# Expert rows passed through tables in DRAM, and a set order of the first loads, in a two-layer encoder

**Profiler page.** How to read it: one execution, slowest core, us unless ns; L and a number is a source line. 1 busy time by engine, 2 the same in 40 slices (tenths; PEclk the granted TensorE clock), 3 DMA queues, 4 the chain that set the end, 5 groups by cost and what they waited for, 6 DMA issues and landing times.

```text
span 2002.0 us, 26350 instructions
## 1 busy us (share of the span) xinstructions
PE 1851.5 (92%) x8510; PEld 1487.8 (74%) x8510; DVE 1392.6 (70%) x1748; ACT 1106.3 (55%) x1636; POOL 155.5 (8%) x183
## 2 busy tenths in 40 slices
PE   5899998887999789999888779999999999999997
PEld 4687876676788667787677667877787778777875
DVE  4644666556455665556655568888988888888887
ACT  3354453344444444544435357777777677777775
POOL 2070003001000104200201000000000000000000
PEclk9899998999999999999999979999999999999998
DMA  9443534333555355344344149999999999999994
GB/s 287 161 140 117 161 112 136 126 127 129 177 185 184 123 196 168 127 137 137 114 148 137 64 156 361 322 361 319 362 321 362 321 358 324 356 323 361 322 361 154
DMA packets 302166, 442.25 MB, mean 221 GB/s; under 512 B 15216, under 2 KB 226032, under 8 KB 302096
## 3 DMA queue, kind: packets, MB, share of 16 engines
q1 hardware_dynamic: 294960, 422.63, 62.5%
q0 software_dynamic: 5392, 18.42, 3.2%
q10 hardware_dynamic: 1744, 0.27, 0.1%
HBM read 436.02 MB, written 5.24 MB: 220 GB/s over the span
## 4 chain that ended last, share of the span: by engine, by line
PE 86%; DVE 6%; ACT 3%; POOL 2%; DMA 1%; issue 1%; DVEq 0%; SPq 0%; ACTq 0%; POOLq 0%
PE ps L1495 26%; PE ps L1497 24%; PE ps L1496 24%; PE ps L1597 4%; PE ps L1624 2%; PE ps L1851 2%; PE ps L1612 1%; PE ps L1648 1%; DVE w_lo L276 1%; DMA raw<-in_w_in_dram 1%; PE ps L1562 1%; PE ps L1862 1%; ACT w_hi L271 1%; DVE E L1133 1%; PE ps L1575 1%
## 5 line engine op out<-in xcount | busy, mean ns | idle before, releaser
L276 DVE TENSOR_TENSOR w_lo<-raw,w_hi 128x1024 fp32r<-128x1024 f32 (+2 forms) x806 | 954.3, 1224 | 260.0 <-ACT w_hi L271 252.3
L271 ACT ACTIVATE w_hi<-raw 128x1024 fp32r<-128x1024 f32 (+2 forms) x806 | 806.7, 1047 | 285.3 <-PE ps L1497 273.3
L1495 PE MATMUL ps<-w_hi,oT_hi 128*128 128x512 f32 (+1 forms) x968 | 398.9, 412 | 20.4 <-DVE oT_lo L913 6.3
L1497 PE MATMUL ps<-w_hi,oT_lo 128*128 128x512 f32 (+1 forms) x968 | 383.2, 396 | 0.0
L1496 PE MATMUL ps<-w_lo,oT_hi 128*128 128x512 f32 (+1 forms) x968 | 382.6, 395 | 0.0
L1495 PE MATMUL ps<-w_hi,hT_hi 128*128 128x512 f32 (+1 forms) x752 | 302.7, 403 | 36.4 <-DVE w_lo L276 13.3
L1496 PE MATMUL ps<-w_lo,hT_hi 128*128 128x512 f32 (+1 forms) x752 | 296.5, 394 | 0.0
L1497 PE MATMUL ps<-w_hi,hT_lo 128*128 128x512 f32 (+1 forms) x752 | 296.3, 394 | 0.0
L1495 PEld LDWEIGHTS ps<-w_hi,oT_hi 128*128 128x128 f32 x968 | 185.4, 191 | 74.8 <-DVE w_lo L276 9.3
L1497 PEld LDWEIGHTS ps<-w_hi,oT_lo 128*128 128x128 f32 x968 | 185.4, 192 | 41.1
L1496 PEld LDWEIGHTS ps<-w_lo,oT_hi 128*128 128x128 f32 x968 | 185.9, 192 | 32.7
(11 more groups left out here) (211 smaller groups left out, 1680.9 us busy)
## 6 DMA issues: line engine op xcount, KB each, us to landing
raw<-in_moe_w_gate_dram SPq DMA_DIRECT2D x176, 512.0 KB, 5.0
raw<-in_moe_w_up_dram SPq DMA_DIRECT2D x176, 512.0 KB, 6.3
raw<-in_moe_w_down_dram SPq DMA_DIRECT2D x176, 512.0 KB, 4.7
raw<-in_w_in_dram SPq DMA_DIRECT2D x72, 512.0 KB, 4.6
raw<-in_mem_wkv_dram SPq DMA_DIRECT2D x32, 512.0 KB, 5.0
raw<-in_w_branch_dram SPq DMA_DIRECT2D x24, 512.0 KB, 4.5
raw<-in_w_in_dram SPq DMA_DIRECT2D x24, 480.0 KB, 7.5
raw<-in_dense_w_gate_dram SPq DMA_DIRECT2D x22, 512.0 KB, 4.0
```

What stands on the lines that cost most here:

```text
L271: nc.scalar.activation(w_hi[:, hi_slot(us), 0:w], raw_of(us), ACT.Copy).then_inc(s_hi, 1)
L276: nc.vector.tensor_tensor(w_lo[:, hi_slot(us), 0:w], raw_of(us), w_hi[:, hi_slot(us), 0:w].bitcast(f32), ALU.subtract).then_inc(s_lo, 1)
L1495: T.matmul(out, a_hi, b_hi, start=start, stop=False)
L1497: return T.matmul(out, a_lo, b_hi, start=False, stop=stop)
```

**Timings so far.**

| what | before |
|---|---|
| median of three runs | 2006.9 us (2006.11 to 2007.37) |
| the profiled execution's own time | 2003.8 us |
| its span in the profile | 2002.0 us |
| PE busy | 1851.5 us (92%) |
| VectorE busy | 1392.6 us (70%) |
| ScalarE busy | 1106.3 us (55%) |
| GpSimd busy | 155.5 us (8%) |
| DMA, mean over the span | 221 GB/s, 442.25 MB |
| chain that ended last | PE 86%, DVE 6%, ACT 3%, POOL 2%, DMA 1% |

**Computes.**

```python
def moe_swiglu(h, w_router, b_router, w_gate, w_up, w_down):
    logits = jnp.einsum('bsd,de->bse', h, w_router) + b_router
    top_val, top_idx = lax.top_k(logits, TOP_K)               # 2 of 8
    top_w = jax.nn.softmax(top_val, axis=-1)
    gates = jnp.einsum('bsk,bske->bse', top_w, jax.nn.one_hot(top_idx, N_EXPERTS))
    y = jnp.zeros_like(h)
    for e in range(N_EXPERTS):
        y = y + gates[..., e:e + 1] * swiglu(h, w_gate[e], w_up[e], w_down[e])
    return y

for layer in range(DEPTH):
    x = x + rms_norm(hybrid_mixer(rms_norm(x, ...), ...), ...)
    x = x + rms_norm(memory_cross_attention(...), ...)
    x = x + rms_norm(swiglu(...) if layer == 0 else moe_swiglu(...), ...)
```

**Change tried.** The rows of the experts now travel through two tables in DRAM of 2048 rows (256 for each expert), with GpSimd as the carrier. The normalized rows are written once, in fp32, by four indirect DMAs to the place of their token in its expert's part. Each expert's 128 rows are then loaded into `S1` by a plain DMA and transposed on TensorE; its outputs are copied by ScalarE and stored to the second table by a plain DMA. At the end four indirect DMAs bring each token's two output rows back, and VectorE weights and adds them. One-hot matrices, gather and scatter matmuls are gone, and the low part of the expert's rows is taken after the transposition. Both tables are zeroed beforehand, one in each layer, behind the group-query rows.

The first loads are put in an order: router constants and rotary table leave ScalarE's queue and are issued by SyncE behind the third tile of weights; the second gain and the memory rows wait until the first tile has landed; the small gains are issued behind the first normalization. Some small VectorE and ScalarE steps in the first projection move with them.

```diff
+        xg_dram = nc.dram_tensor("expert_rows", (NE * SEQ, D), f32, kind="Internal").ap()
+        yg_dram = nc.dram_tensor("expert_outputs", (NE * SEQ, D), f32, kind="Internal").ap()
...
                     n[0] += 1
+                    if n[0] == 3:
+                        sp.dma_start(rope[:, :, :], A["rope"].rearrange("(t p) c -> p t c", p=P)).then_inc(s_const, 16)
+                        sp.dma_start(iota[:, :], A["consts"][1]).then_inc(s_const, 16)
+                        sp.dma_start(wr[:, :, :], A["moe_w_router"][0].rearrange("(k p) e -> p k e", p=P)).then_inc(s_const, 16)
+                        sp.dma_start(brt[:, :], A["moe_b_router"][0].partition_broadcast(P)).then_inc(s_const, 16)
...
+            def expert_rows():
+
+                pool.wait_ge(s_zero, 64)
+                pool.wait_ge(s_idx, 1)
+                pool.wait_ge(s_hrow, 1)
+                for c in range(2):
+                    for t in range(NT):
+                        nc.gpsimd.indirect_dma_start(
+                            out=xg_dram, out_offset=bass.IndirectOffsetOnAxis(ap=idx[:, 2 * c + t:2 * c + t + 1], axis=0),
+                            in_=ZU[:, t, D:2 * D], in_offset=None).then_inc(s_moved, 16)
+
+                pool.wait_ge(s_res, NT * (3 * DEPTH - 1))
+                pool.wait_ge(s_moved, 64)
+                pool.wait_ge(s_rounds, 1)
+                nr = pool.value_load(rounds[0:1, 0:1], min_val=1, max_val=2)
+
+                def held():
+
+                    nc.gpsimd.sem_inc(s_turn, 1)
+
+                def load(e, pr, r):
+                    nc.gpsimd.dma_start(S1[:, e, :], xg_dram[bass.ds(pr * (2 * SEQ) + r * P + SEQ * e, P), :]).then_inc(s_xe, 16)
+
+                def store(e, pr, r, q):
+                    pool.wait_ge(s_y, q * 2 + (e + 3))
+                    held()
+                    nc.gpsimd.dma_start(yg_dram[bass.ds(pr * (2 * SEQ) + r * P + SEQ * e, P), :],
+                                        y_next[:, e, :]).then_inc(s_moved, 16)
+
+                with pool.Fori(0, nr) as r:
+                    load(0, 0, r)
+                    with pool.Fori(0, NE // 2 - 1) as pr:
+                        q = pool.snap(r * (NE // 2) + pr)
+                        pool.wait_ge(s_gath, q * 2 + 1)
+                        held()
+                        load(1, pr, r)
+                        store(0, pr, r, q)
+                        pool.wait_ge(s_gath, q * 2 + 2)
+                        held()
+                        load(0, pool.snap(pr + 1), r)
+                        store(1, pr, r, q)
+                    pr = NE // 2 - 1
+                    q = pool.snap(r * (NE // 2) + pr)
+                    pool.wait_ge(s_gath, q * 2 + 1)
+                    held()
+                    load(1, pr, r)
+                    store(0, pr, r, q)
+                    store(1, pr, r, q)
+                pool.wait_ge(s_moved, nr * (16 * NE) + 64)
+                held()
+                for c in range(2):
+                    for t in range(NT):
+                        nc.gpsimd.indirect_dma_start(
+                            out=ZU[:, t, D * c:D * c + D], out_offset=None, in_=yg_dram,
+                            in_offset=bass.IndirectOffsetOnAxis(ap=idx[:, 2 * c + t:2 * c + t + 1], axis=0)).then_inc(s_back, 16)
...
             step(nc.gpsimd.memset(mhalf[:, :], -0.5))
+            step(nc.gpsimd.memset(zeros[:, :], 0.0))
+            pool.wait_ge(s_raw[0], 32)
             load_gain(1)
-            load_small(0)
             mem_rows()
-            pool.wait_ge(s_const, 64)
             for L in range(DEPTH):
                 norm(N_MIX, 0.5)
+                if L == 0:
+                    load_small(0)
                 norm(N_MEM)
                 rsqrt((N_LAT, N_LAT + 2, Q_LORA), (N_LAT + 2, N_LAT + 4, KV_LORA))
                 pool.wait_ge(s_acc, T_MEM[L])
+                pool.wait_ge(s_const, 64)
                 gqa_rows(L)
+                for half in range(2):
+                    nc.gpsimd.dma_start((xg_dram, yg_dram)[L].rearrange("(n p) d -> p n d", p=P)[:, :, 512 * half:512 * half + 512],
+                                        zeros[:, :].unsqueeze(1).broadcast_to([P, NE * SEQ // P, 512])).then_inc(s_zero, 16)
...
-                    nc.gpsimd.memset(S1[:, :, :], 0.0).then_inc(s_added, 1)
+                    expert_rows()
...
             act.dma_start(ident[:, :], A["consts"][0]).then_inc(s_ident, 16)
-            act.dma_start(rope[:, :, :], A["rope"].rearrange("(t p) c -> p t c", p=P)).then_inc(s_const, 16)
-            act.dma_start(iota[:, :], A["consts"][1]).then_inc(s_const, 16)
-            act.dma_start(wr[:, :, :], A["moe_w_router"][0].rearrange("(k p) e -> p k e", p=P)).then_inc(s_const, 16)
-            act.dma_start(brt[:, :], A["moe_b_router"][0].partition_broadcast(P)).then_inc(s_const, 16)
...
-                ins = nc.scalar.activation(rows_hi[:, t, :], ZU[:, t, 0:D], ACT.Copy, scale=rstd[:, N_FFN + t:N_FFN + t + 1])
-            ins.then_inc(s_hrow_hi, 1)
+                ins = nc.scalar.activation(ZU[:, t, D:2 * D], ZU[:, t, 0:D], ACT.Copy, scale=rstd[:, N_FFN + t:N_FFN + t + 1])
+            ins.then_inc(s_hrow, 1)
...
             def gather_hi(e, q):
                 act.wait_ge(s_gath, q * 2 + (e + 1))
-                nc.scalar.activation(ohT[:, e, :], ps[:, 7, 0:SEQ], ACT.Copy).then_inc(s_ohT, 1)
-                nc.scalar.activation(oT_hi[:, :, 0:P],
+                nc.scalar.activation(oT_hi[:, :, P * e:P * e + P],
                                      ps[:, 2 * e:2 * e + 2, :].rearrange("p b (k s) -> p (b k) s", k=4),
                                      ACT.Copy).then_inc(s_gath_hi, 1)
 
-            def y_hi(e, q):
+            def y_rows(e, q):
                 act.wait_ge(s_used, q * (11 * LOOP_UNITS) + (FFN0[1] + FFN_UNITS * (e + 1)))
-                nc.scalar.activation(oT_hi[:, :, P:2 * P],
-                                     ps[:, 2 * e:2 * e + 2, :].rearrange("p b (k s) -> p (b k) s", k=4),
-                                     ACT.Copy).then_inc(s_yhi, 1)
+                act.wait_ge(s_moved, q * 32 + (64 + 16 * e))
+                nc.scalar.activation(y_next[:, e, :].rearrange("p (b n) -> p b n", b=2), ps[:, 2 * e:2 * e + 2, :],
+                                     ACT.Copy).then_inc(s_y, 1)
...
+            dve.wait_ge(s_acc, c.rdy + 2)
+            rk = ps[:, acc_bank(c.acc + 1), 0:16].rearrange("p (t e) -> p t e", t=NT)
+            link(V.tensor_tensor(RB, rk, FIRST.unsqueeze(1).broadcast_to([P, NT, NE]), ALU.add))
+            link(V.tensor_tensor(PICK, OH12, RB.unsqueeze(1).broadcast_to([P, 2, NT, NE]), ALU.mult))
+            link(V.tensor_reduce(IDXF.rearrange("p (c t) -> p c t", c=2), PICK, AX, ALU.add))
+            V.tensor_copy(idx[:, :], IDXF).then_inc(s_idx, 1)
+            link(V.tensor_reduce(MX, ps[:, acc_bank(c.acc + 1), 16:24], AX, ALU.max))
+            link(V.tensor_scalar(NR, MX, float(P), 1.0, ALU.is_gt, ALU.add))
+            V.tensor_copy(rounds[:, :], NR).then_inc(s_rounds, 1)
...
+            dve.wait_ge(s_back, 64)
+            for t in range(NT):
+                ins = V.tensor_scalar(scratch[:, D * t:D * t + D], ZU[:, t, 0:D], W1[:, t:t + 1], None, ALU.mult)
+            link(ins)
+            for t in range(NT):
+                V.scalar_tensor_tensor(S1[:, t, :], ZU[:, t, D:2 * D], W2[:, t:t + 1], scratch[:, D * t:D * t + D],
+                                       ALU.mult, ALU.add).then_inc(s_comb, 1)
+            dve.wait_ge(s_comb, NT)
...
-            def gather(e, q, added):
-
-                pe.wait_ge(s_oh, q * 2 + (e + 1))
-                pe.wait_ge(s_added, added)
-                for t in range(NT):
-                    T.transpose(ps[:, 7, P * t:P * t + P], oh[:, t, :].bitcast(f32), ident[:, :])
+            def gather(e, q):
+
+                i = q * 2 + e
+                pe.wait_ge(s_xe, i * 16 + 16)
+                pe.wait_ge(s_y, i + 1)
                 for k in range(8):
-                    out = ps[:, 2 * e + k // 4, P * (k % 4):P * (k % 4) + P]
-                    for n in range(4):
-                        t, src = n // 2, (rows_hi, rows_lo)[n % 2]
-                        ins = T.matmul(out, src[:, t, P * k:P * k + P], oh[:, t, :], start=n == 0, stop=n == 3)
+                    ins = T.transpose(ps[:, 2 * e + k // 4, P * (k % 4):P * (k % 4) + P], S1[:, e, P * k:P * k + P],
+                                      ident[:, :])
                 ins.then_inc(s_gath, 1)
-
-            def scatter(e, q):
-
-                pe.wait_ge(s_ylo, q * 2 + (e + 1))
-                pe.wait_ge(s_ohT, q * 2 + 2)
-                for n in range(4):
-                    t, hf = n // 2, n % 2
-                    bk = (6, 7, 2 * e, 2 * e + 1)[n]
-                    for m, src in enumerate((oT_hi, oT_lo)):
-                        ins = T.matmul(ps[:, bk, :], ohT[:, e, P * t:P * t + P], src[:, 4 * hf:4 * hf + 4, P:2 * P],
-                                       start=m == 0, stop=m == 1)
```

(148 more changed lines are left out.)

**Outcome.** New time over old: 0.9923, so faster.

The kernel after takes 1991.51 us (median of seven runs) against 2006.11 us, a ratio of 0.9923 with the interval 0.9901 to 0.9946. In a second comparison of the same two kernels the ratio was 0.9946 (0.9929 to 0.9964). The gain is 0.5 to 0.8%, and the profiled executions tell where it lies: spans of 2002.0 and 1989.9 us, 12.1 us apart.

What follows compares the result with a forecast made beforehand. The prediction took TensorE to bound the expert phase. Terms of minus 30, minus 10, plus 6, plus 10 and plus 4 us summed to minus 20 us, giving 1987 us, range 1972 to 2003.

Steps and rivals of the forecast that it cites:

- The start: First loads: weights land before rival loads, so TensorE starts near 16 us instead of 26; minus 10 us.
- The inner boundaries: Seven boundaries between experts: gather, one-hot transposes and scatter go, eight fp32 transposes come; 4.3 us each, minus 30 us.
- The entry: Before the first expert: rows go to DRAM and back, against the 6.74 us gather and DVE rows; plus 6 us.
- The end: After the last expert: store, wait, four gathers and combination replace subtraction and a 3.67 us scatter; plus 10 us.
- Zeroing and extra traffic: Zeroing 16.8 MB in the mixers and 8 MB more expert traffic; estimated cost 4 us.
- The strongest other side: Expert phase: if queues can't pass 341 GB/s, each expert takes over 104 us, about 2015 us; slower overall given 0.08.

**Why the direction and the time were right, and which term was not.**

**The main cause.** The kernel got faster mainly by the order of its first loads, not by the tables. Put alone into the kernel before, the order gives 0.9957 (0.9943 to 0.9970), 10.7 us of the medians; the tables alone give 0.9981 (0.9969 to 0.9993), 4.3 us. In the profiled executions the first projection matmul moves from 26.3 to 15.9 us, and the tables' three stretches, plus 6.8 at the entry of the expert phase, minus 22.4 inside it and plus 13.1 us at its end, come to minus 2.5 us. The larger part of the change moves the time less.

**The start was sized right, and its cause stood only half in the text.** The prediction gave minus 10 us for weights that come before their rivals; minus 10.4 us was measured. It named memory rows, small gains and router constants together. The split shows that it is mainly GpSimd's loads (second gain, memory rows, nine small gains): with these alone kept back the first matmul is at 16.3 us and the ratio 0.9960, with the constants alone moved it is at 22.4 us and the ratio 0.9990 (0.9979 to 1.0000). In the kernel before, from 10 to 18 us, GpSimd's queue had 73.5% of the DMA engines' time and carried 0.23 MB, and everything together moved 82 GB/s; with it kept back 396 GB/s moved.

The DMA packets in the trace of the kernel before tell which of these loads took the engines. From 10 to 18 us 65% of the engines' time went to 97 packets of 1024 and 2048 bytes on GpSimd's queue, 0.82 to 0.89 us each on average; a 4096-byte packet of the same queue took 0.16 us between 18 and 24 us. Seven of the nine small gains, of 16 or 32 KB, come in just such packets, 16 for each. No run kept the small gains back alone, so that they are the cause is read from the packets and not shown by an experiment. In the kernel after the same kind of packets has 45% of the engines' time from 22 to 30 us, where 194 GB/s move; but TensorE, busy for all of 24 to 36 us, has weights by then and doesn't wait. The Trainium skill says in "DMA: Bandwidth & Descriptors", section "Issuing engines are not separate DMA queues", that DMAs of all issuing engines run on the same 16 DMA engines and interleave; the trace agrees, since the first tile of weights, on SyncE's queue, took 20.98 us to land beside the other queue's packets. The Trainium skill's "Rules for kernel authors" on the same page call transfers under 64 KB mostly overhead; the trace agrees here too, with 65% of the engines' time for 0.15 MB.

That the start came out at 16 us is in part luck. The prediction reached it from the bytes of tokens, gain and weights. With the new order alone the weights have landed by 11.4 us, and the first matmul waits for another path: the gain's load (6.4 us), the scaling, 16 transposes (3.7 us) and the splits. By this chain, weights that land still earlier would not move it.

**The inner boundaries: the step that failed.** The prediction took 4.3 us off each of seven boundaries between experts, where gather and scatter matmuls go and eight transposes come, minus 30 us; the stretch from the first expert matmul to the copy of the last outputs fell by 22.4 us, 3.2 us each. The work was sized right: TensorE's busy time in the stretch fell by 31.3 us, from 808.5 to 777.2, and the new transposes were even cheaper, 1.04 us for eight instead of 1.5. What was left out is the wait that the gather had covered. TensorE used to spend 3.5 us on it while ScalarE and VectorE split the first two weight units; now it is at the next expert sooner, and VectorE still takes the low part of the expert's rows behind both units. TensorE waits 1.0 us for it seven times, 7.3 us in all. With the high and the low part taken between the two units this wait vanished, the stretch fell by another 8.2 us to 780.3, now 30.6 us below the kernel before, and the time by 6.5 us to 1983.81 us.

**Both ends lost, one more than thought.** The entry lost 6.8 us where 6 were forecast. The end, where a store, a wait, four indirect gathers and a combination replace a subtraction and a scatter, lost 13.1 us instead of 10. The landings are not the reason: the prediction took a spill's 4.8 us for each of two, and the store landed after 2.88 us and the last gather after 5.71, together 1.0 us less. Mis-sized are the issues and the combination: the four gathers are issued one behind the other, about 1.0 us each with 0.3 us between, and with the waits for issue and the combination this came to 8.2 us, where the forecast of 10 leaves about 5. Two more us lie behind the combination: the same small GpSimd operation took 1.16 us instead of 0.19, and from the start of the last residual addition to the end 6.6 us passed instead of 5.7. Why these two grew was not tried.

**Zeroing and extra traffic cost less than the 4 us allowed.** From the first projection matmul to the router's mask the kernel took 1132.5 us before, 1133.3 after, 1129.8 when the kernel after was profiled again, and 1130.8 and 1134.4 with the loads or the tables alone: no price stands out of that spread. In the expert phase a full step still takes 8.7 us. The strongest other side, that the DMA could not carry weights and expert rows together, did not come about: slices of the expert phase stand at 358 to 366 GB/s, above the 341 that the kernel before moved from 1200 to 1300 us, and SyncE still waited for free slots. The price named for that case, about 2015 us, does not follow from the prediction's own terms: an expert took 101.4 us before (from one gather to the next), so 104.4 us for each of seven more would add 21 us instead of taking 30, an estimate of about 2038 us.

**The sum.** Minus 10.4, plus 0.8, plus 6.8, minus 22.4 and plus 13.1 give minus 12.1 us, against the minus 20 us forecast; 1987 us was predicted and 1991.51 us measured. The forecast lies that near by luck as well: the inner boundaries missed by 7.6 us and the end by 3.1 to one side and the zeroing by 3.2 to the other, and the medians of seven runs lie 14.6 us apart where the profiled executions lie 12.1 apart.

**What to carry to other kernels.**

Where a chain begins with a load, keep other queues' loads back until that load has landed, small broadcast ones above all, and look at what the DMA engines move per microsecond, not only at how busy they are. When matmuls between two stages are taken away, ask what they covered: the operands of the next stage have to be ready sooner, and the order in which the other engines make them may have to change as well. A round trip through DRAM that hides behind an expert inside the loop stands in the open at both of the loop's ends, here for 20 us more than what it replaced.

**What the runs showed of the hardware.**

Busy DMA engines are no sign of data: the 8 us at 82 GB/s had 93.5% of the engines' time taken by three queues, 65% by 97 packets of 1 and 2 KB that took 0.82 to 0.89 us each. An indirect DMA of 128 rows of 4 KB held GpSimd for 0.93 to 1.18 us at its issue and landed after 3.7 us (median) when it wrote the table and 5.4 us when it read it. Eight fp32 transposes of 128x128 took 1.04 us at full granted clock, and 1.98 us at the first expert, where TensorE had idled for 16.2 us and the granted clock was 0.50, the 1.2 GHz level.
